# Down matrices of the experts loaded in 16 KB runs, with the activations gated and turned by every fourth column

**Profile.** The page is one execution under the profiler, slowest core; times in us unless marked ns, Lnnn a source line. Parts: engine busy times, 40 slices in busy tenths (PEclk is TensorE's granted clock), DMA queues, the critical chain, the costliest instruction groups (busy, mean ns, idle before and its releaser), DMA issues.

```text
span 2485.2 us, 37704 instructions
## 1 busy us (share of the span) xinstructions
PE 2192.3 (88%) x12824; PEld 1808.3 (73%) x12824; DVE 1562.5 (63%) x2276; ACT 1350.3 (54%) x1947; POOL 820.1 (33%) x636
## 2 busy tenths in 40 slices
PE   3899998879589999999963999977949999999994
PEld 1888996754468888888852889967438888888883
DVE  2432324543578888888858424246258888888885
ACT  1221224651178888888843212245218888888883
POOL 2210003450044454544426200034114544445441
PEclk7999999999689999999986999989969999999997
DMA  7255343120479999999943462431258999999983
GB/s 289 104 206 201 109 128 95 53 67 29 200 291 370 369 369 358 367 361 372 366 128 125 164 214 86 144 95 53 85 220 328 357 352 364 364 355 358 354 345 125
DMA packets 120522, 579.10 MB, mean 233 GB/s; under 512 B 23664, under 2 KB 25456, under 8 KB 97904
## 3 DMA queue, kind: packets, MB, share of 16 engines
q1 hardware_dynamic: 100848, 556.82, 60.5%
q0 software_dynamic: 19584, 21.03, 2.4%
HBM read 575.67 MB, written 50.86 MB: 252 GB/s over the span
## 4 chain that ended last, share of the span: by engine, by line
PE 81%; DVE 8%; DMA 3%; ACT 2%; POOL 2%; issue 1%; SPq 1%; POOLq 1%; ACTq 0%; DVEq 0%
PE PS L1218 43%; PE PS L976 20%; PE PS L1147 6%; PE PS L1245 2%; PE PS L912 2%; PE PS L1022 1%; PE PS L1199 1%; PE PS L1039 1%; PE PS L1007 1%; DVE arena L2106 1%; DVE arena L1745 1%; PE PS L1141 1%; DMA arena<-in_ada_w 1%; POOLq L356 1%; DMA arena<-in_numbers 1%
## 5 line engine op out<-in xcount | busy, mean ns | idle before, releaser
L1542 ACT ACTIVATE w_hi<-arena 128x1024 fp32r<-128x1024 f32 x768 | 800.7, 1062 | 108.1 <-PE PS L1218 101.7
L2076 DVE TENSOR_TENSOR w_lo<-arena,w_hi 128x1024 fp32r<-128x1024 f32 x640 | 800.3, 1307 | 25.1 <-ACT w_hi L1542 19.2
L976 PE MATMUL PS<-wc_hi,h_hi 128*128 128x256 f32 x1408 | 412.1, 293 | 27.7 <-DVE h_lo L1753 22.6
L976 PE MATMUL PS<-wc_hi,h_lo 128*128 128x256 f32 x1408 | 403.6, 287 | 0.0
L976 PE MATMUL PS<-wc_lo,h_hi 128*128 128x256 f32 x1408 | 403.4, 287 | 0.0
L883 POOL TENSOR_TENSOR w_lo<-arena,w_hi 128x1024 fp32r<-128x1024 f32 x128 | 347.0, 2711 | 114.8 <-ACT w_hi L1542 114.8
L1218 PE MATMUL PS<-w_hi,x_hi 128*128 128x512 f32 x1024 | 317.4, 391 | 4.3 <-ACT w_hi L1542 4.3
L976 PEld LDWEIGHTS PS<-wc_hi,h_hi 128*128 128x128 f32 x1408 | 275.2, 195 | 62.6 <-issue 62.6
L1218 PE MATMUL PS<-w_lo,x_hi 128*128 128x512 f32 x1024 | 317.1, 391 | 0.0
L1218 PE MATMUL PS<-w_hi,x_lo 128*128 128x512 f32 x1024 | 316.9, 391 | 0.0
L976 PEld LDWEIGHTS PS<-wc_hi,h_lo 128*128 128x128 f32 x1408 | 275.7, 196 | 0.0
(11 more groups left out here) (214 smaller groups left out, 3017.4 us busy)
## 6 DMA issues: line engine op xcount, KB each, us to landing
arena<-in_exp_w_gate SPq DMA_DIRECT2D x64, 2048.0 KB, 10.5
arena<-in_exp_w_up SPq DMA_DIRECT2D x64, 2048.0 KB, 9.9
arena<-in_exp_w_down SPq DMA_DIRECT2D x64, 2048.0 KB, 9.0
arena<-in_w_in SPq DMA_DIRECT2D x64, 512.0 KB, 3.9
arena<-in_ada_w SPq DMA_DIRECT2D x20, 1024.0 KB, 4.9
bc<-in_ada_w SPq DMA_DIRECT2D x20, 1024.0 KB, 4.9
arena<-y_d SPq DMA_DIRECT2D x20, 512.0 KB, 8.5
arena<-in_ada_w SPq DMA_DIRECT2D x4, 2048.0 KB, 14.3
```

The lines of the kernel that those rows point to most:

```text
L976: mm = pe.matmul(bank[:, tile * HC:(tile + 1) * HC], x[:, kk, t * P:(t + 1) * P], y[w % 3][:, k, :], start=(kk == 0 and i == 0 and tile == 0),
L1542: act_e.activation(w_hi[u % N_W][:, :, :], raw(s, u), ACT.Copy).then_inc(S(l, "whi_ready"), 1)
L2076: dve.tensor_tensor(dst, src, hi.bitcast(F32), ALU.subtract).then_inc(S(l, ready), 1)
```

**Timings so far.**

| what | value |
|---|---|
| median of 3 runs | 2480.78 us (2474.97 to 2487.82) |
| profiled execution, its own time | 2487.06 us |
| its span | 2485.2 us |
| PE busy | 2192.3 us, 88% |
| PEld (weight loads) busy | 1808.3 us, 73% |
| DVE busy | 1562.5 us, 63% |
| ACT busy | 1350.3 us, 54% |
| POOL busy | 820.1 us, 33% |
| share of PE in the chain that ended last | 81% |
| stretch 1960 to 2060 us (expert loop): granted clock | 1.00 |
| same stretch: PE busy, DMA busy share, GB/s | 99.53 us of 100, 0.94, 363 |

**Task.**

```python
D_MODEL = 1024; N_EXPERTS = 32; D_FF_EXPERT = 512; MOE_BLOCK = 128

def run(args):
    tok_b, e_b = args
    xb = h_pad[tok_b]                                   # 128 x 1024
    return (jax.nn.silu(xb @ w_gate[e_b]) * (xb @ w_up[e_b])) @ w_down[e_b]

y = lax.map(run, (buf_tok.reshape(nb, MOE_BLOCK), blk_exp)).reshape(P, D)
```

**Patch.** The row of `w_down` that partition p holds as its k-th changes from `k*128 + p` to `4*p + k`, so that a partition's four rows lie one behind the other in HBM. To match, the k-th turned piece of `act` takes the columns `k, k+4, k+8, ...` in place of the k-th 128 columns, and each half of the gating covers the columns of two such pieces. The number of instructions and the elements in each stay as they were.

```diff
                 def expert_down(s, e):
-                    sp.dma_start(wd[s], A["exp_w_down"][l, e].rearrange("(k p) n -> p k n", p=P))\
+                    sp.dma_start(wd[s], A["exp_w_down"][l, e].rearrange("(p k) n -> p k n", p=P))\
                         .then_inc(S(l, f"wd_in{s}"), 16)
...
                             for f in range(2 * half, 2 * half + 2):
                                 mm = pe.transpose(PS[4 + 3 * half][:, f % 2 * P:(f % 2 + 1) * P],
-                                                  act[:, f * P:(f + 1) * P], ident[:, :])
+                                                  act[:, f:FF:4], ident[:, :])
...
                         for half in range(2):
-                            o = slice(2 * half * P, (2 * half + 2) * P)
-                            dve.scalar_tensor_tensor(act[:, o], act[:, o], 0.5, PS[3][:, o], ALU.mult, ALU.mult)\
+                            a, up = (v.rearrange("p (q f) -> p q f", f=4)[:, :, 2 * half:2 * half + 2]
+                                     for v in (act, PS[3][:, :]))
+                            dve.scalar_tensor_tensor(a, a, 0.5, up, ALU.mult, ALU.mult)\
                                 .then_inc(S(l, "a_ready"), 1)
```

**Forecast.** The prediction took TensorE to bound the expert loop, where the change acts. It summed 64 times about 0.0 to 0.03 us, or 0 to 2 us of 2480.78, and forecast 2481 us, range 2472 to 2493.

**Effect.** Change in run time: +0.27%.

| | before | after |
|---|---|---|
| median of 11 runs | 2484.41 us (2474.97 to 2488.25) | 2490.56 us (2487.43 to 2493.27) |
| span of the profiled execution | 2485.2 us | 2488.6 us |
| granted clock, mean | 0.937 | 0.937 |

The ratio after to before is 1.0027, with a 95% interval of 1.0018 to 1.0037. The kernel became slower by some 6 us: little, but clear of the noise.

The account below looks back on a forecast made before the run.

Parts of the forecast that it names:

- TensorE bounds the expert loop: Expert loop, 64 blocks over two layers: 18.25 us from one gating to the next, of which the products' 72 matmuls take 16.54.
- no weight load from HBM stands on its chain: Expert loop: down loads land 8.3 us after issue, slots are refilled over a block early, so larger runs buy nothing.
- the DMA busy share would fall a little: Load queue in the expert loop: 128 runs of 16 KB for 512 of 4 KB ease it a little, time stays.
- the gating operations cost the same: Two gating operations per block: same 256 elements each, accessed in pairs with two skipped, so the same 0.42 us each.
- The slow way that the prediction named: Gating: each operation 0.2 us more, a block 0.3 to 0.4 us, about 2503 us; slower by over 0.5% had chance 0.13.
- the term for the turns of `act`: Four turns per block reading every fourth column: same cost as contiguous; the sum was 0.0 to 0.03 us, 64 times.
- the four strided loads of x's turns: Sign from x's turns, every eighth column: four weight loads take 0.52 us against 0.53 contiguous, so stride costs the same.
- The forecast of no change beyond 0.5%: Whole kernel: 2481 us, range 2472 to 2493; chance 0.78 within 0.5%, 0.09 faster, 0.13 slower.

**Why the kernel became slower by 6 us, and where the prediction held.**

The measured outcome is 2490.56 against 2484.41 us, ratio 1.0027 (1.0018 to 1.0037). Its main cause is the strided weight load of the turns of `act`. When a turn reads every fourth column, its weight load takes 207 ns in place of 141. `act` is turned in two halves, and the first load of each is issued only when VectorE has finished the gating of that half, so that it can't be hidden behind an earlier turn. For the second half this lies on the path: the four turns take 0.84 us in the chain of waits in place of 0.77, the mean period of a block grows from 18.26 to 18.33 us, and 64 blocks pay some 5 us. Three runs pin it down. With the load of the down matrices put back to 4 KB runs and the strides kept, the kernel took 2489.96 us beside 2483.68 of the kernel before. With the 16 KB runs kept and the turns made contiguous, it took 2483.64. With nothing changed in the kernel before but a stride of two in these turns, it took 2489.25.

Point by point:

- That TensorE bounds the expert loop and no weight load from HBM stands on its chain held: after the change too no engine in the loop waits for one. The kernel with 16 KB runs and contiguous turns had a ratio of 1.0000 (0.9988 to 1.0011), so the larger runs gave nothing and took nothing that can be measured.
- That the DMA busy share would fall a little did not hold. Packets of the queue fell from 100,848 to 76,272, but from 1960 to 2360 us, within the expert loop of the second layer, its share of the engines' time went from 89.4% to 90.5%. Over all traces it is 89.1 to 89.7% in the four kernels with 4 KB runs and 90.2 to 90.5% in the two with 16 KB. Four times longer runs carried the same bytes in about the same time of the engines. Nothing of the end time hung on it.
- That the gating operations cost the same when they touch pairs of elements with two skipped between them held: 418 ns, median, before and after. The slow way that the prediction named, a gating half as long again and a time of 2503 us, did not come.
- The step that failed is the term for the turns of `act`, given as 0.00 to 0.03 us a block, 0 to 2 us in all. It measured 0.07 to 0.08 us a block, some 5 us in all. The prediction set the four strided loads of x's turns (0.52 us) against the four contiguous loads of `act`'s (0.53 us) and concluded that a stride costs nothing. These are extents of a group, from the start of its first load to the end of its last, and not durations of loads. The loads of x follow each other every 0.11 us without a gap. Those of `act` come in two pairs of 0.20 us, at 1949.81 and 1950.14 us of the trace before, and the 0.13 us between them are the wait for the second gating, so that the two sums agree by chance. The single loads of these two groups, also in the trace before, took 188 ns with the stride and 141 without. That was a sign of the cost, though not proof: the loads of the products, whose 128 columns lie in one run, also took 188 ns there.
- What such a load costs depends on what stands ahead of it. With x's eight turns of a block made contiguous in the kernel before, their loads fell from 188 to 140 ns and the kernel took 2481.9 us beside 2483.68, ratio 0.9995 (0.9983 to 1.0006). No gain is to be measured: four of them follow the turns of `act` and still start 0.11 us apart, and the other four end ahead of a wait for the gating. On this the Trainium skill, in "TensorE: Matmul & The Clock Gate", section "Step-by-step: what each phase is for", says that the next tile's weights load while the matmul of this one runs. These runs agree for loads that may go ahead (0.11 us from turn to turn with loads of 140 and of 188 ns), and show also the case of a load that may not: after the wait the matmul of the second half's first turn grew from 327 to 374 ns, that of its second turn only from 273 to 284.
- The forecast of no change beyond 0.5%, 2481 us with a range of 2472 to 2493, contained the outcome, but near its upper end and with a real slowdown that its sum did not have. The median of the kernel before itself was 2480.78 us in the first three runs and 2484.41 in eleven, so part of the distance to 2481 is the noise of the first runs. That the forecast of the size held owes something to luck: the range was wide enough for a cost that the sum did not have.

That the exposed first load is the part that is paid is read from single records of the timelines and from the run with x's turns; no run made the first load alone contiguous. About 1 us between the 5 us of the loop and the 6 us of the medians is within the interval and is not explained.

**What to carry to other kernels.**

Price an access pattern by the duration of a single instruction of the same kind (141 against 188 or 207 ns for the turns here), not by the extent of a group whose members overlap or pause. Then ask what stands ahead of it: here the longer weight load was free in a row of turns and was paid for the most part where TensorE had just waited for another engine. A reordering that needs a stride somewhere is best put where there is idle time: here the engine that writes `act` took it over at no cost in time, though also without a gain, because the larger runs of the load changed a queue on which nobody waited.

**What the runs showed of the hardware that was not expected.**

- In the turns of `act`, a weight load of 128 columns of float32 takes 141 ns from a contiguous run, 206 ns with 8 bytes from element to element, and 207 ns with 16. In the turns of x it takes 188 ns with 32 bytes, and 140 contiguous. There is no half price for the smaller stride. The 140 ns are not those of every contiguous load: the products' loads of 128 rounded columns in one run (`x_hi[:, k, :]`) took 188 ns in the kernel before (line L1218, count, busy us and mean ns, from 1960 to 2360 us).

```profile
L1218 PEld LDWEIGHTS PS<-w_hi,x_hi 128*128 128x128 f32 x350 | 65.7, 188 | 13.6
```

- The Trainium skill, in "SBUF — State Buffer", section "Door 1: The DMA port swizzle (why `[64,N]` ≈ `[32,N]`)", has lines of 16 bytes, with full speed from two accesses in a line on. At a stride of 8 bytes two elements fall into each such line, and the load still took the full 206 ns, so for this load the measurement decides against it.
- VectorE paid nothing for a half of the gating in pairs of elements, 418 ns, nor for one that reads only its PSUM operand by every fourth element, 418 ns. The first gating step, with both its SBUF and its PSUM operand read by every fourth element, took 1104 ns in place of 689 in the kernel before:

```profile
L2098 DVE SCALAR_TENSOR_TENSOR arena<-arena,PS 128x512 f32<-128x512 f32 x64 | 44.1, 689 | 32.8 <-ACT arena L1551 32.8
```

  Which of the two operands, or both together, makes it so slow was not tried.
- A load of 2 MB in 128 runs of 16 KB took the DMA engines no less time than one in 512 runs of 4 KB. With a quarter of the packets for the down loads, the queue's share from 1960 to 2360 us was 90.2 and 90.5%, against 89.1 to 89.7% in four traces with 4 KB. The median from issue to landing was 7.9 and 8.2 us, against 8.1 to 8.3: no difference that stands out.
